# Weight high parts in two halves around the key copies, tie ranks by doubling, earlier gathers, and a reordered schedule of masks, values and transitions

### What does this kernel compute?

```
h = rms_norm(x, norm1)
qa, ka, va, qi, ki, wi, qb, kb, vb, ga, gb = split(h @ w_in)      # norms and rotary on q and k
# A: score = sum_h relu(qi . ki) * wi ; idx = top_k(score, n) ; attention over the chosen keys
#    prompt n = 64, sample n = 256 of 1025 positions; equal scores go to the lower index
# B: the best 3 past blocks of 256 by q . mean(k), and the own block
o_a = dsa(qa, qi, wi, cache_a_k, cache_a_v, cache_idx_k)           # caches are paged: rows gathered
o_b = moba(qb, cache_b_k, cache_b_v)
x = x + (sigmoid(ga) * (o_a @ w_proj_a) + sigmoid(gb) * (o_b @ w_proj_b)) @ w_out
up = rms_norm(x, norm2) @ w_up                                     # 1024 -> 5632
a, b = split(conv_b + causal depthwise conv of width 3 over up)
x = x + (silu(a) * b) @ w_down                                     # 2816 -> 1024
```

### What was edited?

Five things are changed. The `hi` copy of a unit that starts in the half-by-half stage becomes two copies of 1024 columns, one ahead of the half's stage copies (the key copies among them) and one behind them, and VectorE's `lo` for it moves one half later. The ranks of ties are computed with three shifted additions over padded buffers between `prep("ties")` and `post("ties")`, in place of seven dependent additions in `post("ties")`. GpSimd issues a gather up to two halves sooner. The masks, the exponentials, the transposes and most value products stand one half later, the last attention pair one half sooner. At two transitions ScalarE's order is changed: `split_o("a")` ahead of the last gate tile's evacuation, and the sample's last silu and split pieces inside the last turn of the feed-forward loop.

```
-PAIR_AT = [37, 41, 45, 48, 52, 56, 60, 64]
+PAIR_AT = [37, 41, 45, 48, 52, 56, 60, 63]
-ROWS_AT = {("a", 0): 27, ("a", 1): 32, ("b", 0): 45, ("b", 1): 49}
+ROWS_AT = {("a", 0): 28, ("a", 1): 32, ("b", 0): 46, ("b", 1): 50}
-EXP_AT = {"a": 46, "b": 51}
-PT_AT = {"a": (47, 47, 48), "b": (52, 52, 53)}
-PV_AT = {("a", 0): 50, ("a", 1): 55, ("b", 0): 58, ("b", 1): 61}
+EXP_AT = {"a": 47, "b": 52}
+PT_AT = {"a": (48, 48, 49), "b": (53, 53, 54)}
+PV_AT = {("a", 0): 51, ("a", 1): 55, ("b", 0): 59, ("b", 1): 62}
-for _h, _m in ((41, "ties"), (42, "selfa"), (43, "mask0"), (44, "mask1"), (44, "selfb")):
+for _h, _m in ((41, "ties"), (43, "selfa"), (44, "mask0"), (45, "mask1"), (45, "selfb")):
-PREP_AT = {..., 40: ["ties"], 41: ["qzb"], 42: ["selfa"], 43: ["mask0"], 44: ["mask1"]}
+PREP_AT = {..., 40: ["ties"], 41: ["qzb"], 43: ["selfa"], 44: ["mask0"], 45: ["mask1"]}

 # GpSimd, after lo(u)
-                while GR <= nxt < len(GATHERS) and used_at(nxt - GR) <= h0:
+                while GR <= nxt < len(GATHERS) and used_at(nxt - GR) <= h0 + 2:
                     gather(nxt)

 # ScalarE
+            def hi_half(u, part):
+                n = UW // 2
+                if part == 0:
+                    act.wait_ge(raw_landed[u % RAW], 32 * (u // RAW + 1))
+                    wait_unit_used(act, u - SPL)
+                ins = nc.scalar.activation(split_part(whi, u, part * n, part * n + n), raw_part(u, part * n, part * n + n), ACT.Copy)
+                if part == 0:
+                    ordered(ins)
+                else:
+                    ins.then_inc(hi_done, 1)
             for h in range(END):
                 t = h // 2
+                if h == HALVES:
+                    split_o("a")
                 if h % 2 == 0 and 1 <= t <= NT_IN:
                     evacuate(t - 1)
...
-                if h == HALVES:
-                    split_o("a")
                 if starts_unit(h) is not None:
-                    hi(starts_unit(h) + 1)
+                    hi_half(starts_unit(h) + 1, 0)
...
                 for s in STEPS_AT.get(h, ()):
                     stage_copy(STEP_NO[s])
+                if starts_unit(h) is not None:
+                    hi_half(starts_unit(h) + 1, 1)
...
+                if j == NF - 1:
+                    sample_silu(1)
                 for i in range(2):
                     c0(j, i)
                     last_rows(j, i)
+                if j == NF - 1:
+                    sample_hi(1)
+                    sample_silu(2)
                 act.wait_ge(conv_done, 2 * j + 1)
                 nc.scalar.activation(cv[:, 2, :], cv[:, 0, :], ACT.Silu).then_inc(silu_ready, 1)
...
-            sample_silu(1)
+            sample_hi(2)
             g_split(NF - 1)
-            sample_hi(1)
-            sample_silu(2)
-            sample_hi(2)

 # VectorE, prep("ties")
-                    done(nc.vector.tensor_tensor(tie[:, 1], sx[:], th, ALU.is_equal))
+                    done(nc.vector.memset(ranks[0][:, :, 0:4], 0.0))
+                    done(nc.vector.tensor_tensor(ranks[0][:, :, 4:], sx[:], th, ALU.is_equal))
...
                 ins.then_inc(prepared, 1)
                 dve.wait_ge(prepared, PREP_NO[m])
+                if m == "ties":
+                    for n in (1, 2):
+                        done(nc.vector.memset(ranks[n][:, :, 0:4], 0.0))
+                    for n, back in enumerate((1, 2, 4)):
+                        src, dst = ((ranks[0], ranks[1]), (ranks[1], ranks[2]), (ranks[2], ranks[1]))[n]
+                        done(nc.vector.tensor_tensor(dst[:, :, 4:4 + CR], src[:, :, 4:4 + CR], src[:, :, 4 - back:4 + CR - back], ALU.add))
 # VectorE, post("ties")
-                    done(nc.vector.tensor_copy(sxs[:, :, 0], MISC[:, NB:2 * NB]))
-                    done(nc.vector.tensor_copy(sxs[:, :, CR], MISC[:, 2 * NB:3 * NB]))
-                    for c in range(1, CR):
-                        done(nc.vector.tensor_tensor(sxs[:, :, c], sxs[:, :, c - 1], tie[:, 1, :, c - 1], ALU.add))
+                    done(nc.vector.tensor_tensor(sxs[:, :, 0:CR], ranks[1][:, :, 4:4 + CR],
+                                                 MISC[:, NB:2 * NB].rearrange("p (b o) -> p b o", o=1).broadcast_to([P, NB, CR]), ALU.add))
+                    done(nc.vector.tensor_scalar(sxs[:, :, CR], MISC[:, 2 * NB:3 * NB], 1.0, None, ALU.add))
...
-                if h >= 1 and starts_unit(h - 1) is not None:
-                    lo(starts_unit(h - 1) + 1)
+                if h >= 2 and starts_unit(h - 2) is not None:
+                    lo(starts_unit(h - 2) + 1)
```

More of the change, by code:

```diff
@@ L166 @@
 X_AT = 4
-PREP_AT = {-1: ["page"], 7: ["wdiag"], 13: ["qbi"], 25: ["qza"], 40: ["ties"], 41: ["qzb"], 42: ["selfa"], 43: ["mask0"], 44: ["mask1"]}
+PREP_AT = {-1: ["page"], 7: ["wdiag"], 13: ["qbi"], 25: ["qza"], 40: ["ties"], 41: ["qzb"], 43: ["selfa"], 44: ["mask0"], 45: ["mask1"]}
 for _i in range(LEVELS + 1):
@@ L348, in build_layer @@
         spread = [x[:].rearrange("p a t -> p (a t)")[:, 0:512] for x in (rot, std)]
+        ranks = [x[:, 0:NB * (CR + 5)].rearrange("p (b c) -> p b c", b=NB)
+                 for x in (pvs[:].rearrange("p a c -> p (a c)"), hit[:].rearrange("p n b c -> p (n b c)"),
+                           hit[:].rearrange("p n b c -> p (n b c)")[:, NB * (CR + 5):])]
         both = banks[:, 6:8, :].rearrange("p h c -> p (h c)")
@@ L1551, in prep @@
                     done(nc.vector.tensor_tensor(tie[:, 0], sx[:], th, ALU.is_gt))
-                    done(nc.vector.tensor_tensor(tie[:, 1], sx[:], th, ALU.is_equal))
+                    done(nc.vector.memset(ranks[0][:, :, 0:4], 0.0))
+                    done(nc.vector.tensor_tensor(ranks[0][:, :, 4:], sx[:], th, ALU.is_equal))
                     done(nc.vector.tensor_reduce(cnt[:, 0:NB], tie[:, 0], AX_X, ALU.add))
-                    ins = nc.vector.tensor_reduce(cnt[:, NB:2 * NB], tie[:, 1, :, 0:CR], AX_X, ALU.add)
+                    ins = nc.vector.tensor_reduce(cnt[:, NB:2 * NB], ranks[0][:, :, 4:4 + CR], AX_X, ALU.add)
                 ins.then_inc(prepared, 1)
                 dve.wait_ge(prepared, PREP_NO[m])
+                if m == "ties":
[4 more added lines that the diff above has]
+                        done(nc.vector.tensor_tensor(dst[:, :, 4:4 + CR], src[:, :, 4:4 + CR], src[:, :, 4 - back:4 + CR - back], ALU.add))
             def ident3(n):
@@ L1587, in post @@
                 elif m == "ties":
-                    done(nc.vector.tensor_scalar(sign[:], MISC[:, 0:NB], -1.0, float(TOPK_S), ALU.mult, ALU.add))
-                    done(nc.vector.tensor_copy(sxs[:, :, 0], MISC[:, NB:2 * NB]))
-                    done(nc.vector.tensor_copy(sxs[:, :, CR], MISC[:, 2 * NB:3 * NB]))
-                    for c in range(1, CR):
-                        done(nc.vector.tensor_tensor(sxs[:, :, c], sxs[:, :, c - 1], tie[:, 1, :, c - 1], ALU.add))
+                    done(nc.vector.tensor_scalar(sign[:], MISC[:, 0:NB], -1.0, float(TOPK_S + 1), ALU.mult, ALU.add))
+                    done(nc.vector.tensor_tensor(sxs[:, :, 0:CR], ranks[1][:, :, 4:4 + CR],
+                                                 MISC[:, NB:2 * NB].rearrange("p (b o) -> p b o", o=1).broadcast_to([P, NB, CR]), ALU.add))
+                    done(nc.vector.tensor_scalar(sxs[:, :, CR], MISC[:, 2 * NB:3 * NB], 1.0, None, ALU.add))
                     done(nc.vector.tensor_tensor(keep[:], sxs[:], sign[:].rearrange("p (b o) -> p b o", o=1).broadcast_to([P, NB, CR + 1]), ALU.is_lt))
-                    done(nc.vector.tensor_tensor(keep[:], keep[:], tie[:, 1], ALU.mult))
+                    done(nc.vector.tensor_tensor(keep[:], keep[:], ranks[0][:, :, 4:], ALU.mult))
                     done(nc.vector.tensor_tensor(keep[:], keep[:], tie[:, 0], ALU.add))
```

### Where does the old version spend its time?

How to read it: one execution, slowest core, us unless ns; L and a number is a source line. 1 busy time by engine, 2 the same in 40 slices (tenths; PEclk the granted TensorE clock), 3 DMA queues, 4 the chain that set the end, 5 groups by cost and what they waited for, 6 DMA issues and landing times.

```text
span 524.1 us, 9900 instructions
## 1 busy us (share of the span) xinstructions
PE 467.4 (89%) x3884; PEld 435.7 (83%) x3884; DVE 346.9 (66%) x707; ACT 263.9 (50%) x523; POOL 130.8 (25%) x114
## 2 busy tenths in 40 slices
PE   2999898869887989994798999999999999979997
PEld 2887798858876777883798999899999999979996
DVE  3566748888987347332477679888788887853441
ACT  4544344516554356551745555655665566643251
POOL 2455424315321045530218353400000010110000
PEclk9999889999998889997999899999999999989999
DMA  9975447523652255956233555566675655445401
GB/s 270 312 235 141 143 186 252 172 81 89 215 202 80 81 185 142 279 129 154 80 116 127 160 163 161 154 169 172 196 194 163 172 183 173 158 151 168 162 22 41
DMA packets 97715, 84.27 MB, mean 161 GB/s; under 512 B 3070, under 2 KB 90614, under 8 KB 97662
## 3 DMA queue, kind: packets, MB, share of 16 engines
q1 hardware_dynamic: 90786, 64.09, 42.0%
q0 software_dynamic: 5248, 18.88, 10.4%
q10 hardware_dynamic: 1636, 0.69, 0.5%
HBM read 81.73 MB, written 2.10 MB: 160 GB/s over the span
## 4 chain that ended last, share of the span: by engine, by line
PE 45%; DVE 23%; ACT 15%; issue 12%; POOL 2%; DMA 2%; ACTq 1%; DVEq 0%; POOLq 0%
PE pw L989 30%; ACT whi L686 10%; DVE wlo L1433 5%; PE pw L1146 2%; DVE cv L1843 2%; DMA ring<-in_cache_b_v,index 2%; DVE glo L1849 2%; DVE cv L1840 2%; PE pw L1051 1%; DVE hit L1544 1%; PE pw L1098 1%; PE pw L1062 1%; PE pw L1199 1%; PE pw L1117 1%; PE pw L1182 1%
## 5 line engine op out<-in xcount | busy, mean ns | idle before, releaser
L1433 DVE TENSOR_TENSOR wlo<-raw,whi 128x2048 fp32r<-128x2048 f32 (+4 forms) x59 | 123.5, 2093 | 70.6 <-ACT whi L686 70.3
L686 ACT ACTIVATE whi<-raw 128x2048 fp32r<-128x2048 f32 (+2 forms) x59 | 110.1, 1866 | 40.9 <-PE pw L989 40.9
L989 PE MATMUL pw<-xhi,wlo 128*128 128x264 f32 x360 | 112.3, 312 | 4.6 <-DVE xlo L1713 2.8
L989 PE MATMUL pw<-xlo,whi 128*128 128x264 f32 x360 | 104.9, 291 | 0.0
L989 PE MATMUL pw<-xhi,whi 128*128 128x264 f32 x360 | 104.5, 290 | 0.0
L989 PE MATMUL pw<-nhi,wlo 128*128 128x264 f32 x320 | 91.6, 286 | 1.1 <-POOL nlo L665 0.8
L989 PE MATMUL pw<-nlo,whi 128*128 128x264 f32 x320 | 90.7, 283 | 0.0
L989 PE MATMUL pw<-nhi,whi 128*128 128x264 f32 x320 | 90.6, 283 | 0.0
L554 POOL TENSOR_TENSOR wlo<-raw,whi 128x832 fp32r<-128x832 f32 (+2 forms) x19 | 43.6, 2292 | 161.0 <-ACT whi L686 161.0
L989 PEld LDWEIGHTS pw<-xhi,wlo 128*128 128x128 f32 x360 | 70.7, 196 | 11.8 <-issue 9.8
L989 PE MATMUL pw<-ghi,wlo 128*128 128x264 f32 x240 | 70.7, 294 | 5.9 <-POOL glo L659 2.7
(11 more groups left out here) (337 smaller groups left out, 733.9 us busy)
## 6 DMA issues: line engine op xcount, KB each, us to landing
raw<-in_w_up SPq DMA_DIRECT2D x44, 512.0 KB
raw<-in_w_in SPq DMA_DIRECT2D x10, 1024.0 KB
raw<-in_w_down SPq DMA_DIRECT2D x8, 1024.0 KB
raw<-in_w_in SPq DMA_DIRECT2D x13, 512.0 KB
raw<-in_w_out SPq DMA_DIRECT2D x4, 1024.0 KB
raw<-in_w_down SPq DMA_DIRECT2D x4, 768.0 KB
raw<-in_w_proj_a SPq DMA_DIRECT2D x4, 512.0 KB
raw<-in_w_proj_b SPq DMA_DIRECT2D x4, 512.0 KB
```

Of the source, the lines that this page charges most:

```text
L686: nc.scalar.activation(split_part(whi, u, 0, n), raw_part(u, 0, n), ACT.Copy).then_inc(hi_done, 1)
L989: ins = nc.tensor.matmul(bank[:, col:col + T], weight(w, k), x[:, chunk(k), :], start=(first and n == 0 and q == 0), stop=(last_ and n == ...
L1433: nc.vector.tensor_tensor(split_part(wlo, u, 0, n), raw_part(u, 0, n), split_part(whi, u, 0, n).bitcast(F32), ALU.subtract).then_inc(lo_do ...
```

### What were the times without the change?

| what | value |
|---|---|
| time, median of 3 runs | 526.91 us |
| the profiled execution's own time | 525.91 us |
| its span | 524.1 us |
| TensorE matmul busy | 467.4 us (89%) |
| VectorE busy | 346.9 us (66%) |
| ScalarE busy | 263.9 us (50%) |
| GpSimd busy | 130.8 us (25%) |
| mean granted TensorE clock | 0.971 of full speed |

### Did it help?

The kernel now needs 4.4% less time.

The changed kernel takes 503.43 us, the median of 4 runs (503.23 to 504.53), against 526.81 us for the kernel before (526.27 to 527.98, 4 runs). The ratio is 0.956, with a 95% interval of 0.954 to 0.959: 23.4 us, or 4.4%, are gone. That is inside the range of 502 to 518 us and 5.6 us under the 509 us forecast.

What follows compares the result with a forecast made beforehand. TensorE, busy for 467.4 of 524.1 us, was taken to set the end. Gains of 9.5, 5.8, 3.5 and 2 us made 20.8, less 2.8 given back: 526.9 - 18 = 509 us, between 502 and 518.

Steps and rivals of the forecast that it cites:

- The main cause: At branch B's last gathered values: an earlier gather removes a 7.8 us wait and 1.7 us of slower products, 9.5 us.
- The masks: At the mask wait: fewer dependent additions and a later mask remove 3.3 us; with the slow clock behind it, 5.8 us.
- The transposes: At the transposes: moving the exponential removes a 2.0 us wait for ScalarE; with about 1.5 us of clock, 3.5 us.
- The down-projection: At the down-projection: TensorE's 2.73 us wait for the sample's low parts shrinks to about 0.7 us, gaining 2 us.
- The give-back: Across the kernel: 2.8 us taken off for later high and low parts, VectorE's longer list and waits filling opened gaps.
- The way to the other side: At weight units: later parts make TensorE wait 1.5 us at some 15, 22 us, giving about 531 us; slower: chance 0.04.
- the larger chance: For the whole kernel: faster by over 0.3% with a chance of 0.93, against 0.03 within 0.3% and 0.04 slower.

### Why was the prediction right, and where it missed?

**The main cause.** The last gathered values of branch B came 7.75 us late because GpSimd issued their gather, at 234.78 us, behind the low part of a weight unit, which ran for 3.2 us beside VectorE's own part:

```profile
230.11 1.43 DVE L1433 TENSOR_TENSOR wlo<-raw,whi 128x1216 fp32r<-128x1216 f32 x1 [1.34 <-ACT whi L686]
230.15 3.21 POOL L554 TENSOR_TENSOR wlo<-raw,whi 128x832 fp32r<-128x832 f32 x1 [8.88 <-ACT whi L686]
```

Issued ahead of that, they arrive in time: between A's second value products and the down-projection the changed kernel gains 9.8 of its 22.3 us of span, nearly all of it at that wait. With this one line alone the kernel before ran in 518.3 us, 8.2 us faster, and with it alone undone the changed kernel took 510.92 us, 7.5 us slower. The prediction said 9.5 us: 7.8 of waiting and 1.7 because the 64 products behind the wait had taken 3.64 us instead of 1.96. Both parts are in the trace: no wait, and 1.95 us. It had the gather issued some 14 us sooner; with the line alone it came 11.2 us sooner, which was enough.

**The masks.** Forecast was 5.8 us: a wait of 3.3 us and 2.5 us of work at half clock behind it. Measured are 5.5 us between the tie sums and the end of the masks, with no wait for the self mask left. Rows of the profile for these stretches (columns: PE, PEld, DVE, ACT, POOL busy, granted clock, DMA share, GB/s), first the kernel before, then the one after:

```profile
161.00:173.00 12.00, 8.74 (x64) 8.49 (x64) 9.78 (x35) 5.19 (x12) 1.96 (x1) 0.73 0.01 3
```

```profile
158.00:173.00 15.00, 14.27 (x132) 12.50 (x130) 10.32 (x35) 9.08 (x21) 1.95 (x1) 1.00 0.44 133
```

A clock of 0.73 became 1.00. The size was right and the reason only in part, so that the closeness is partly luck. The prediction gave the gain to the shorter ranks and the later mask. The later mask did almost nothing: with the old schedule tables put back in the changed kernel the wait was 0.21 us. The ranks took away one part of the wait: with the seven additions put back it was 1.51 us, with additions and tables 1.63 us, and either way 1.4 us were lost, at a clock of 1.00 behind the wait. The other part was GpSimd. In the kernel before, its low part of a weight unit ran beside the additions, and one of them lasted 1.8 us where its six twins lasted 0.175 us, and ended with the low part:

```profile
162.68 1.96 POOL L554 TENSOR_TENSOR wlo<-raw,whi 128x832 fp32r<-128x832 f32 x1 [11.68 <-ACT whi L686]
162.86 1.80 DVE L1593 TENSOR_TENSOR sxs<-sxs,tie 128x8 f32<-128x8 f32 x1
```

The split high parts moved this away, which the prediction did not have: the low part comes 6.7 us behind the tie sums in the changed kernel, and 1.3 us in the kernel before. With the high parts whole again it came 1.3 us behind them once more and held an instruction for 1.92 us, and TensorE waited 1.77 us for the mask, at a clock of 1.00 behind the wait. So either part alone cost 1.4 to 1.8 us, and the two together, as in the kernel before, 5.5 us with the fall of the clock. No run puts back just these two, so that the sum is read from the kernel before.

**The transposes.** Forecast was 3.5 us from an exponential with no weight copy ahead. The wait is gone. With all schedule tables put back the kernel took 510.65 us, and waits of 1.06 and 0.77 us stood at the transposes again. But the term did not arrive in full: between the masks and the end of A's second value products the changed kernel gains only 1.5 us, since a wait of 2.28 us for A's gathered values took its place, with a slower clock behind it (2.79 us for the 64 products).

**The down-projection.** Forecast was 2 us: a wait of 2.73 us less some 0.7 us that would stay. 0.64 us stayed, as said, but the gain was 2.9 us: the slower clock that had followed the long wait (0.50 from 463.4 to 466.8 us) went too, and the sum left it out. No run undoes ScalarE's new order by itself. But from the down-projection's second unit to the end the changed kernel takes 57.2 us, and so does each of the five kernels in which another part of the change is put back; the kernel before takes 60.1 us, and so does the one with the early gather alone.

**The give-back.** The sum took 2.8 us off for parts finished later and for waits that move into opened gaps. This is the step that missed, and it missed by its sign: the terms that were added up make 20.8 us, and the span fell by 22.3. There was a give-back of about 2 us, at A's values, as told. Against it stood a gain that the sum did not hold at all. Splitting the high part lets the stage and key copies through, and it moves GpSimd's low parts. With it undone the kernel took 507.84 us, 4.4 us slower: it was 8.2 us behind at the end of the masks, and 3.7 of these came back at A's values. The stretch in which the index scores are made, 55 to 70 us, first the kernel before, then the one after:

```profile
55.00:70.00 15.00, 13.34 (x91) 12.01 (x90) 9.13 (x17) 5.67 (x10) 6.07 (x4) 0.80 0.54 180
```

```profile
55.00:70.00 15.00, 14.91 (x124) 13.73 (x125) 9.57 (x21) 7.80 (x17) 7.75 (x6) 1.00 0.60 190
```

TensorE's waits for ScalarE's copies had been 5.1 us up to 92 us and are 1.5 us in the kernel after, and the clock rose from 0.80 to 1.00; the lead is 5.6 us at 90 us. Of this, 4.8 us are gone 29 us later. There VectorE, with the threshold search, rotary and the prompt's selection, sets the pace. The changed kernel, three stretches:

```profile
98.00:102.00 4.00, 1.15 (x10) 0.94 (x8) 3.73 (x10) 1.37 (x2) 2.07 (x1) 1.00 0.61 209
102.00:107.00 5.00, 2.95 (x14) 2.67 (x14) 4.71 (x11) 0.76 (x2) 0.00 (x0) 0.61 0.01 2
107.00:112.00 5.00, 4.46 (x20) 4.49 (x21) 4.65 (x13) 0.16 (x1) 0.00 (x0) 0.50 0.00 0
```

VectorE is busy for 13.1 of 14 us, TensorE waits 3.4 and 2.0 us for it, and its clock falls to half. The fall need not come with the change: with only the early gather undone the stretch from 107 to 112 us ran at a clock of 1.00, and that kernel then stood 2.2 us ahead of the changed one. From there to the tie sums 1.8 us come anew: TensorE waits 3.7 us for the search's counts in the kernel before and 2.2 us in the one after. So 2.6 us stand at the tie sums that the forecast lacked.

**The way to the other side.** It was feared that split high parts and later low parts would make TensorE wait for weight units, 1.5 us at some 15 of them. The waits of the changed kernel show none for a weight's high or low part. The later high part did cost something, but through GpSimd: behind its low part stands the gather of A's values, which starts 3.2 us after the scores that free its slots instead of 0.4 us.

The direction came out as the larger chance had it. The time lies 1.4 us inside the lower end of the range, because two gains were not in the sum: 2.6 us ahead of the tie sums and 0.9 us of clock in the down-projection.

### What carries over to other kernels?

Where an in-order queue holds both compute and transfers, read what stands ahead of a late transfer: one gather issued ahead of one subtraction was worth about 8 of 23 us. Price a wait as the wait plus the slow clock behind it, at every place alike. Where GpSimd and VectorE work at the same time, look for VectorE instructions that last longer than their twins, and at what GpSimd does meanwhile. And split a long copy that stands ahead of short urgent ones, but follow who waits for its second half: here another queue did, with a transfer behind it.

### What did the runs show of the hardware?

A gather of 0.5 MB is a short instruction and a long transfer. On GpSimd it mostly lasts 0.94 us, and from issue to landing the kernel before shows 4.1, 7.2 and 12.6 us (minimum, median, maximum over the 32 gathers of this size, those of keys and values). The Trainium skill, page "Perfetto Trace Analysis", section "DMA Instruction — SWDGE (GPSIMD)", states that the profiler's end of such an instruction is the end of writing descriptors, not of moving data. The trace agrees: the gather shown for 0.94 us at 234.78 us released TensorE at 244.76 us. The page "DMA: Bandwidth & Descriptors" of the Trainium skill, section "Anatomy of one DMA — SWDGE (gpsimd) path", gives a fit of 2.0 us plus bytes over 436 GB/s; by an estimate from it one gather of 524,288 bytes would take 3.2 us. The gathers here take over twice that in the median, with several in flight at once, and the measurement decides.

VectorE and GpSimd hold each other up. In the eight profiles 53 instructions of VectorE last over 0.9 us more than the median of their kind. All 53 overlap a low part that GpSimd is subtracting. The 33 short ones among them end with it, 0.02 to 0.3 us later; the other 20 are VectorE's own low parts, which end 1.2 to 1.3 us later. Two short ones in the kernel with the old tables alone put back, by its timeline of GpSimd and VectorE:

```profile
101.00 2.07 POOL L557 TENSOR_TENSOR wlo<-raw,whi 128x896 fp32r<-128x896 f32 x1 [8.51 <-ACT whi L697]
101.24 0.18 DVE L1610 SCALAR_TENSOR_TENSOR kept<-pw,cand 128x24 f32<-128x24 f32 x1
101.70 1.41 DVE L1561 TENSOR_TENSOR cand<-kept,bits 128x24 int32<-128x24 int32 x1
...
120.59 1.95 POOL L557 TENSOR_TENSOR wlo<-raw,whi 128x832 fp32r<-128x832 f32 x1 [4.89 <-ACT whi L697]
120.64 2.13 DVE L1563 TENSOR_TENSOR hit<-sxs,cand 128x216 f32<-128x216 f32 x1
```

The twins of `cand` took 0.18 us, those of `hit` 0.38 us. Not every instruction is held: `kept`, which reads one operand from a matmul's result `pw`, ran beside the same low part in its usual 0.18 us. It goes the other way too. Where VectorE's low part starts just ahead, GpSimd's lasts 3.2 us in place of 2.0, as ahead of the late gather at 230 us. No run takes the low parts away from GpSimd, so this rests on the overlaps alone. Where the two engines meet depends on the program: in the kernel before, and in it with the gather alone changed, the long instructions stand at the same lines. So an edit that shifts either engine can earn or cost time at a place that it was not meant for, as the split did at the masks.
